# The last quarter of the experts' down product in three passes, and the copy and store of y moved behind the next slot's up roundings, in a streaming mixture-of-experts step

## Chip, cores and metric

One core of one Trainium2 chip. The time is device microseconds from one launch to its end. The kernel before takes 806.66 us (median of 3 runs, 806.48 to 807.0).

## What is computed

A trunk of one layer over 640 tokens (512 of a prompt, 8 groups of 16 of running streams) with 1024 channels: stick-breaking attention, then a mixture of 16 experts, then a final norm. The change lies in the mixture of experts and in the router ahead of it.

```
def _grouped_moe(h, router_w, router_bias, w_gate, w_up, w_down):
    t = h.reshape(-1, D_MODEL)
    s = jax.nn.sigmoid((t @ router_w).astype(jnp.float32))
    ...
    for e in range(N_EXPERTS):
        he = jax.nn.silu(t @ w_gate[e]) * (t @ w_up[e])
        out = out + gates[:, e:e + 1] * (he @ w_down[e])
```

`w_gate` and `w_up` are 1024 x 512, `w_down` is 512 x 1024, all fp32.

## The kernel before

The attention stage fills about the first half of the time and is not touched. The router then sorts each token's two copies into **slots** of 128 rows, each slot of one expert: here 18 of them, numbered 0 to 17 (m = 16; slots 1 to 16 are the turns of a hardware loop over j, the first and the last slot are written out). Nothing schedules the instructions: each engine runs its own list in the order in which it is written, and waits on counting semaphores.

**Three passes.** An fp32 product is formed from parts: for each operand a rounded part (`hi`, type fp32r) and the remainder (`lo`). TensorE adds hi x hi, hi x lo and lo x hi. ScalarE makes the rounded part of the weights by a copy (`hi_unit`, L521), VectorE the remainder by a subtraction (`lo_unit`, L525), both in **units** of 128 x 1024 in a ring of four places, `w_hi` and `w_lo`. TensorE counts `unit_used` up when it has read a unit, and ScalarE waits for that before it fills the place again. `hi_ready` and `lo_ready` count the filled ones. A slot uses 11 units: 4 of the gate weights, 4 of the up weights, and 3 of the down weights (`KS = 3`, `WUNITS = 2 * RING + KS`). The fourth quarter of the down product is done in plain fp32, from the raw weights in `exp_w` and from the unsplit fourth quarter of `hidT`.

**One turn j of the loop:**
- TensorE: `half_in(j, 0)` (gate product into bank 0 of `z`), `turn_hid(j - 1)` and `next_slot(j)` (transposes of the previous slot's `hid` and of the next slot's rows), `half_in(j, 1)` (up product, bank 1), `split_out(j)` (down product of slot j - 1, banks 2 and 3, which ends with `down_ready`). The loop's turn begins with the gate product; the prediction counts a slot from one `turn_hid` to the next.
- ScalarE: a small Sigmoid on `zero_a` (L777), `this_up` (4 up roundings, each behind the gate unit whose place it takes; then Sigmoid of the gate product into `sig`, L731, behind the whole gate product), `last_down` (rounds `hidT`, L738, then 3 down units), `next_x_hi` (L748), `next_gate` (4 gate units of the next slot), and `keep_y(j - 1)` (L766: waits for `down_ready`, copies y out of banks 2 and 3 into `y_slot`, waits for the copy, issues the store into `slots_out`, L769).
- VectorE: 4 up remainders, the fourth quarter of `hidT` as a copy (L1005) and the remainder of the others (L1006), `gate_by_sig` (L1017: `sig` times the gate product, so that sigmoid becomes silu), 3 down remainders, `keep_hid` (L1023), `x_slotT_lo` (L983), 4 gate remainders of the next slot.
- SP: the loads of the weights of an expert two ahead, gate, up and down separately, each when the old weights are used up; for down that is `down_ready`.

Ahead of the blocks above, `slot_expert` and `slot_fetched` (L529, L532) read from the table `slot_tab` which expert the slot has and which count of loads it must wait for. Such a read is an instruction of the engine's own queue.

After the loop `keep_y(m)` and the last slot are written out; POOL gathers the rows of y back to the tokens, and a last selection product with `last_pick` adds the last slot. In the router ScalarE takes exp of the negated logits (L693), and VectorE adds one and takes the reciprocal.

Of the kernel before, what the change touches and what calls it, by code (L numbers as in the profile page):

```python
# [13 lines left out]
ALU = mybir.AluOpType  # L14
# [37 lines left out]
def build(nc, io, ctx):  # L52
# [152 lines left out]
    sb("h2_tok_end", [P, NT * D - 2 * D - 2 * FE - KF * P - NT * P])  # L205
# [4 lines left out]
    KS = 3  # L210
    WUNITS = 2 * RING + KS
# [24 lines left out]
    hidT_hi = nc.alloc_sbuf_tensor_at("hidT_hi", [P, KS, P], F32R, offset=tmp_at, align_bytes=32)  # L236
    hidT_lo = nc.alloc_sbuf_tensor_at("hidT_lo", [P, KS, P], F32R, offset=tmp_at + 4 * KS * P, align_bytes=32)
# [96 lines left out]
    last_down_loaded = sem("last_down_loaded")  # L334
# [41 lines left out]
    sig_step = sem("sig_step")  # L376
# [28 lines left out]
    def phase_b_sync(sp):  # L405
# [69 lines left out]
        sp.wait_ge(lo_ready, units_before(m) + 2 * RING + KS)  # L475
        sp.nop(nofuse=True)
        sp.wait_ge(exp_loaded[2], 16 * (m + 1))
        sp.nop(nofuse=True)
        load_down(sp, *before, range(0, KS), exp_loaded[2])
        sp.wait_ge(down_ready, m)  # L480
        sp.nop(nofuse=True)
        load_down(sp, *before, range(KS, KF), last_down_loaded)
# [21 lines left out]
    def load_down(sp, e, cond, ks, done):  # L504

        dst = exp_w[:, bass.ds(e % 2, 1), 8192 + ks[0] * D:8192 + ks[0] * D + len(ks) * D].rearrange("p b (k f) -> p b k f", f=D)
        src = io["exp_w_down"][0].rearrange("e (p k) f -> p e k f", p=P)
        sp.dma_start(dst, src[:, bass.ds(e, 1), ks[0]:ks[0] + len(ks)], cond=cond).then_inc(done, 16)

    def units_before(j):  # L510


        return 0 if isinstance(j, int) and j == 0 else j * WUNITS - KS
# [115 lines left out]
    def phase_b_act(act):  # L629
# [63 lines left out]
        act.activation(s_e[:, :, :], fill_ps[:, 0, 0:NT * NE].rearrange("p (t e) -> p t e", e=NE), ACT.Exp,  # L693
                       scale=-1.0).then_inc(sig_exp, 1)
# [13 lines left out]
        m = act.value_load(slot_tab[0:1, TAB_N:TAB_N + 1], min_val=NE - 2, max_val=MAX_SLOTS - 2)  # L708
        act.wait_ge(table_set, 1)
        act.activation(zero_a[:, :], eps1[:, :], ACT.Sigmoid).then_inc(table_set, 1)  # L710
        act.wait_ge(table_set, 2)
# [3 lines left out]
        def this_up(j):  # L715

            if isinstance(j, int):
# [9 lines left out]
            if isinstance(j, int):  # L727
# [23 lines left out]
        def next_gate(j, us=range(RING)):  # L751
# [3 lines left out]
            for u in us:  # L755
                if isinstance(j, int):
                    act.wait_ge(unit_used, RING + u + 1)
                else:
                    act.wait_ge(unit_used, units_before(j) + 2 * RING + min(u + 1, KS))
                hi_unit(act, b, u)  # L760

        def keep_y(j):

            act.wait_ge(down_ready, j + 1)
# [10 lines left out]
        with act.Fori(1, m + 1) as j:  # L775
            act.wait_ge(table_set, j + 1)
            act.activation(zero_a[:, :], eps1[:, :], ACT.Sigmoid).then_inc(table_set, 1)  # L777
# [5 lines left out]
        act.wait_ge(table_set, m + 2)  # L783
        act.activation(zero_a[:, :], eps1[:, :], ACT.Sigmoid).then_inc(table_set, 1)
        b = slot_expert(act, m + 1) % 2
        act.wait_ge(exp_loaded[1], slot_fetched(act, m + 1))
        for u in range(RING):
            act.wait_ge(unit_used, units_before(m + 1) + u + 1)
            hi_unit(act, b, RING + u)
            if u == 1:  # L790
                keep_y(m)
        act.wait_ge(unit_used, units_before(m + 1) + RING)
        act.wait_ge(hid_ready, m + 2)
        act.activation(sig[:, :], zb(0), ACT.Sigmoid).then_inc(gate_sig, 1)
        act.wait_ge(pick_turned, 1)
        act.activation(last_pick_T[:, :], turned_pick, ACT.Copy).then_inc(pick_kept, 1)
        act.wait_ge(table_set, m + 3)
        act.activation(zero_a[:, :], eps1[:, :], ACT.Sqrt).then_inc(table_set, 1)
        act.wait_ge(down_ready, m + 2)
# [42 lines left out]
    def phase_b_dve(dve):  # L842
# [44 lines left out]
        step(dve.tensor_scalar_add(s_e[:, :, :], s_e[:, :, :], 1.0))  # L887
        step(dve.reciprocal(s_e[:, :, :], s_e[:, :, :]))
# [112 lines left out]
        def keep_split_hidT(j):  # L1001

            whole = fill_ps[:, 0, :].rearrange("p (k c) -> p k c", c=P)
            dve.wait_ge(hidT_hi_ready, j + 1)
            dve.tensor_copy(hidT[:, KS:KF, :], whole[:, KS:KF, :])  # L1005
            dve.tensor_tensor(hidT_lo[:, :, :], whole[:, 0:KS, :], hidT_hi[:, :, :].bitcast(F32),  # L1006
                              ALU.subtract).then_inc(hidT_kept, 1)
# [27 lines left out]
        gate_by_sig(0)  # L1035
# [50 lines left out]
        gate_by_sig(m + 1)  # L1086
# [9 lines left out]
        dve.wait_ge(down_ready, m + 2)  # L1096
# [72 lines left out]
    def phase_b_pe(pe):  # L1169
# [141 lines left out]
        def split_out(j):  # L1311

            b = slot_expert(pe, j - 1) % 2
            pe.wait_ge(exp_loaded[2], slot_fetched(pe, j - 1))
            pe.wait_ge(y_slot_kept, j)
            pe.wait_ge(hidT_kept, j)
            for k in range(KS):
                pe.wait_ge(lo_ready, units_before(j) + 2 * RING + k + 1)
                for c in range(2):
# [3 lines left out]
                    mm = acc(zb(2 + c), hidT_lo[:, k, :], w_hi[:, k, cols])  # L1323
# [49 lines left out]
        pe.wait_ge(last_down_loaded, 16)  # L1373
# [635 lines left out]
```

## Time and profile before

| | |
|---|---|
| median of the runs | 806.66 us |
| profiled execution: its time, its span | 809.8 us, 808.0 us |
| TensorE matmuls busy | 755.4 us, 93% |
| TensorE weight loads busy | 568.8 us, 70% |
| VectorE busy | 559.0 us, 69% |
| ScalarE busy | 417.8 us, 52% |
| GpSimd busy | 67.5 us, 8% |
| DMA, mean over the span | 265 GB/s |

The busy shares are means over stages that have different limits. The loop runs from about 450 to 748 us, and what decides there is read from the timeline of a slot: when each engine starts a step, and what it waited for. A matmul's length in the timeline reaches beyond the start of the next one, since they are pipelined; the distance between starts is what a matmul costs.

### The profile page before, as it was taken

The page shows a single profiled execution, that of the slowest core. Times are in us where ns is not written, and L with a number is a line of the kernel's source. Part 1 is how long each engine was busy: PE and PEld are TensorE (multiplying, and loading weights), DVE is VectorE, ACT ScalarE, POOL GpSimd, SP SyncE. Part 2 cuts the span into 40 slices and gives each one's busy share as a digit, 9 for nine tenths or more (in the row PEclk, how much of TensorE's full clock was granted, in tenths as well). Part 3 has the DMA queues.
Part 4 walks back from the last instruction along what each step waited for, and adds up shares of the span by engine and source line. Part 5 has one row for each costly group of instructions (what it writes and reads, how often), then busy time and mean ns, then how long its engine had stood idle before and what let it go on. Part 6 is the DMA issues. An engine that isn't in the chain of part 4 may idle for free.

```text
span 808.0 us, 13378 instructions
## 1 busy us (share of the span) xinstructions
PE 755.4 (93%) x4212; PEld 568.8 (70%) x4213; DVE 559.0 (69%) x735; ACT 417.8 (52%) x487; POOL 67.5 (8%) x95
## 2 busy tenths in 40 slices
PE   2899999999999999699988899999999999999987
PEld 0467878778787877478855677777778777777632
DVE  0295573846557373965668878888878888888587
ACT  5333242333414233823445677777777777777503
POOL 3000000000000001620006700000000000000140
PEclk9889999999999999899989999999999999999989
DMA  8946295957849595510088898587999999997563
GB/s 312 351 148 196 97 342 154 348 152 269 251 174 354 145 343 200 172 31 1 1 329 347 332 381 330 230 337 286 380 393 388 400 392 396 409 397 260 193 234 130
DMA packets 95996, 213.85 MB, mean 265 GB/s; under 512 B 4635, under 2 KB 55899, under 8 KB 89828
## 3 DMA queue, kind: packets, MB, share of 16 engines
q1 hardware_dynamic: 90644, 194.16, 66.0%
q0 software_dynamic: 2880, 10.49, 3.5%
q10 hardware_dynamic: 2448, 8.91, 2.7%
q8 instruction: 13, 0.21, 0.1%
q14 instruction: 11, 0.08, 0.0%
HBM read 181.56 MB, written 44.56 MB: 280 GB/s over the span
## 4 chain that ended last, share of the span: by engine, by line
PE 82%; DVE 7%; DMA 4%; issue 2%; ACT 2%; POOL 1%; ACTq 1%; SPq 0%; DVEq 0%; POOLq 0%
PE z L1171 37%; PE fill_ps L1878 20%; PE z L1878 7%; PE z L1135 5%; DMA ada_w<-in_ada_w 2%; PE z L1919 2%; PE z L1270 2%; PE z L1790 2%; PE fill_ps L1796 2%; PE fill_ps L1171 1%; POOL slots_in L558 1%; PE fill_ps L1135 1%; PE fill_ps L1303 1%; PE fill_ps L1790 1%; DVE o_lo L1720 1%
## 5 line engine op out<-in xcount | busy, mean ns | idle before, releaser
L525 DVE TENSOR_TENSOR w_lo<-exp_w,w_hi 128x1024 fp32r<-128x1024 f32 x192 | 223.2, 1217 | 51.7 <-ACT w_hi L521 51.5
L521 ACT ACTIVATE w_hi<-exp_w 128x1024 fp32r (+1 forms) x192 | 196.1, 1055 | 57.2 <-PE z L1171 40.8
L1171 PE MATMUL z<-w_hi,x_slotT_hi 128*128 128x512 f32 x288 | 122.1, 424 | 3.3 <-ACT x_slotT_hi L748 1.3
L1171 PE MATMUL z<-w_lo,x_slotT_hi 128*128 128x512 f32 x288 | 113.4, 394 | 0.0
L1171 PE MATMUL z<-w_hi,x_slotT_lo 128*128 128x512 f32 x288 | 90.7, 396 | 0.1
L1878 PE MATMUL fill_ps<-h_hi,wp_hi 128*128 128x512 f32 x192 | 77.6, 404 | 1.5 <-DVE h_lo L1660 1.5
L1878 PE MATMUL fill_ps<-h_lo,wp_hi 128*128 128x512 f32 x192 | 77.1, 402 | 0.0
L1878 PE MATMUL fill_ps<-h_hi,wp_lo 128*128 128x512 f32 x192 | 76.6, 399 | 0.0
L1594 ACT ACTIVATE ew_w<-z 128x1536 f32<-128x1536 f32 x16 | 22.5, 1452 | 89.5 <-PE z L1919 89.5
L1171 PEld LDWEIGHTS z<-w_hi,x_slotT_hi 128*128 128x128 f32 x288 | 54.2, 188 | 20.5 <-issue 5.5
L1171 PEld LDWEIGHTS z<-w_lo,x_slotT_hi 128*128 128x128 f32 x288 | 54.2, 188 | 14.9 <-issue 3.8
L1728 DVE TENSOR_TENSOR_SCAN ew_a<-ew_a,zeros 128x256 f32<-128x256 f32 (+3 forms) x80 | 56.0, 774 | 11.7 <-ACT ew_a L1586 11.7
L1171 PEld LDWEIGHTS z<-w_hi,x_slotT_lo 128*128 128x128 f32 x288 | 53.9, 188 | 13.4 <-DVE x_slotT_lo L963 0.5
L1171 PE MATMUL z<-exp_w,hidT 128*128 x96 | 47.2, 626 | 1.0 <-DVE hidT L1012 1.0
L1878 PEld LDWEIGHTS fill_ps<-h_hi,wp_hi 128*128 128x128 f32 x192 | 36.6, 190 | 12.6 <-DVE h_lo L1660 3.3
L812 POOL TENSOR_TENSOR wo_lo<-ada_w,wo_hi 128x512 fp32r<-128x512 f32 x8 | 15.9, 2014 | 319.4 <-ACT wo_hi L1575 319.4
L1878 PEld LDWEIGHTS fill_ps<-h_hi,wp_lo 128*128 128x128 f32 x192 | 36.6, 191 | 8.0
L1878 PEld LDWEIGHTS fill_ps<-h_lo,wp_hi 128*128 128x128 f32 x192 | 36.7, 191 | 7.6
L1551 ACT ACTIVATE wp_hi<-w_pair 128x1024 fp32r<-128x1024 f32 x24 | 24.7, 1057 | 27.4 <-DMA w_pair<-in_sb_w_qkv 27.2
L1171 PE MATMUL z<-w_hi,hidT_hi 128*128 128x512 f32 x96 | 38.3, 399 | 0.0
L1171 PE MATMUL z<-w_hi,hidT_lo 128*128 128x512 f32 x96 | 38.0, 396 | 0.0
L1171 PE MATMUL z<-w_lo,hidT_hi 128*128 128x512 f32 x96 | 37.8, 394 | 0.0
(328 smaller groups left out, 1247.7 us busy)
## 6 DMA issues: line engine op xcount, KB each, us to landing
exp_w<-in_exp_w_gate SPq DMA_DIRECT2D x18, 2048.0 KB
exp_w<-in_exp_w_up SPq DMA_DIRECT2D x18, 2048.0 KB
exp_w<-in_exp_w_down SPq DMA_DIRECT2D x17, 2048.0 KB
ada_w<-in_ada_w SPq DMA_DIRECT2D x12, 2048.0 KB, 11.4
slots_in<-zeros SPq DMA_DIRECT2D x7, 2048.0 KB, 13.0
w_pair<-in_sb_w_qkv SPq DMA_DIRECT2D x24, 512.0 KB, 5.3
slots_out<-y_slot ACTq DMA_DIRECT2D x17, 512.0 KB, 9.9
x_slot<-slots_in SPq DMA_DIRECT2D x16, 512.0 KB, 9.9
```

The source lines that it names most:

```text
L521: act.activation(w_hi[:, u % RING, :].unsqueeze(1), raw_unit(b, u), ACT.Copy).then_inc(hi_ready, 1)
L525: dve.tensor_tensor(w_lo[:, u % RING, :].unsqueeze(1), raw_unit(b, u), w_hi[:, u % RING, :].bitcast(F32).unsqueeze(1), ALU.subtract).then_ ...
L1135: return pe.matmul(proj_ps(q), lhsT, rhs, start=start, stop=stop, skip_group_check=True)
L1171: return pe.matmul(out, lhsT, rhs, start=start, stop=stop, skip_group_check=True)
L1270: mm = pe.transpose(z[:, 2048 + k * P:2048 + (k + 1) * P], src[:, :].rearrange("p (c k) -> p k c", k=KD)[:, k, :], ident[:, :])
L1551: act.activation(wp_hi[:, c], w_pair[:, c], ACT.Copy).then_inc(wp_hi_ready, 1)
L1594: act.activation(ew_w[:, a], z[:, a], ACT.Copy).then_inc(wT_kept, 1)
L1728: ins = dve.tensor_tensor_scan(backwards(ew_a, first, n), backwards(ew_a, first, n), zeros[:, 0:n], 1.0, ALU.mult, ALU.add)
L1790: mm = pe.matmul(out[CW * g:CW * g + CW, :], c_T[:, k, :], src[:, k, :], start=(k < NG4), stop=(k >= NG4), skip_group_check=True)
L1796: mm = pe.transpose(out[:, i * P:(i + 1) * P], s, ident[:, :])
L1878: return pe.matmul(out, lhsT, rhs, start=start, stop=stop, skip_group_check=True)
L1919: mm = pe.transpose(z[:, h * ZH + dst:h * ZH + dst + P], ew_t[:, h * ZH + src:h * ZH + src + P], ident[:, :])
```

## The change

- The fourth quarter of the down product goes through the ring as well: 12 units a slot (`WUNITS = 3 * RING`), `hidT` is rounded and split whole, and the plain fp32 part of `split_out` is gone, with its reads of the slot table and its `down_ready`.
- `keep_y` leaves the end of the turn: in turn j, from j = 2 on, `keep_y(j - 2)` stands behind the up roundings and the activation of slot j, ahead of `last_down(j)`. Turn 1 is written out ahead of the loop; `keep_y(m - 1)` follows the loop.
- Silu is one activation; `gate_by_sig` and the small Sigmoids are gone. The router's sigmoid is one activation too.
- The down load waits for the last down remainder (`lo_ready`) instead of the product's end; the last down load is no longer in two pieces.

```diff
-    KS = 3
-    WUNITS = 2 * RING + KS
+    WUNITS = 3 * RING
...
-            sp.wait_ge(down_ready, j)
-            sp.nop(nofuse=True)
+            sp.wait_ge(lo_ready, units_before(j) + 3 * RING)
             fetch_over(2, j - 1, *before)
...
-        act.activation(s_e[:, :, :], fill_ps[:, 0, 0:NT * NE].rearrange("p (t e) -> p t e", e=NE), ACT.Exp,
-                       scale=-1.0).then_inc(sig_exp, 1)
+        act.activation(s_e[:, :, :], fill_ps[:, 0, 0:NT * NE].rearrange("p (t e) -> p t e", e=NE),
+                       ACT.Sigmoid).then_inc(sig_exp, 1)
...
-            act.activation(sig[:, :], zb(0), ACT.Sigmoid).then_inc(gate_sig, 1)
+            act.activation(sig[:, :], zb(0), ACT.Silu).then_inc(gate_sig, 1)
...
-            act.activation(hidT_hi[:, :, :], fill_ps[:, 0, 0:KS * P].rearrange("p (k c) -> p k c", c=P),
+            act.activation(hidT_hi[:, :, :], fill_ps[:, 0, :].rearrange("p (k c) -> p k c", c=P),
                            ACT.Copy).then_inc(hidT_hi_ready, 1)
-            for u in range(KS):
+            for u in range(RING):
...
-        with act.Fori(1, m + 1) as j:
-            act.wait_ge(table_set, j + 1)
-            act.activation(zero_a[:, :], eps1[:, :], ACT.Sigmoid).then_inc(table_set, 1)
+        this_up(1)
+        last_down(1)
+        next_x_hi(1)
+        next_gate(1)
+        with act.Fori(2, m + 1) as j:
             this_up(j)
+            keep_y(j - 2)
             last_down(j)
             next_x_hi(j)
             next_gate(j)
-            keep_y(j - 1)
...
-        step(dve.tensor_scalar_add(s_e[:, :, :], s_e[:, :, :], 1.0))
-        step(dve.reciprocal(s_e[:, :, :], s_e[:, :, :]))
...
             keep_split_hidT(j - 1)
-            gate_by_sig(j)
-            rest_of_down(j, range(KS))
+            rest_of_down(j, range(RING))
             keep_hid(j)
...
-            for k in range(KS, KF):
-                for c in range(2):
-                    mm = acc(zb(2 + c), hidT[:, k, :],
-                             exp_w[:, bass.ds(b, 1), 8192 + k * D + c * 512:8192 + k * D + (c + 1) * 512], stop=(k == KF - 1))
-            mm.then_inc(down_ready, 1)
```

TensorE at the end of the down product, before (`ISA` rows compute addresses):

```order
L1171 MATMUL z<-w_hi,hidT_lo 128x512
L1171 ISA
L1171 MATMUL z<-exp_w,hidT 128x512
L1171 ISA
L1171 MATMUL z<-exp_w,hidT 128x512
L1353 ISA
L1353 COMPARE_AND_BRANCH
```

and now:

```order
L1145 MATMUL z<-w_hi,hidT_hi 128x512
L1145 MATMUL z<-w_lo,hidT_hi 128x512
L1145 MATMUL z<-w_hi,hidT_lo 128x512
L1320 ISA
L1320 COMPARE_AND_BRANCH
```

The two fp32 products from the raw weights have become six of the three-pass form (two times the three rows shown).

ScalarE between the activation on the gate product and the rounding of `hidT`, before (`TENSOR_LOAD` reads a word of the slot table):

```order
L731 ACTIVATE sig<-z 128x512
L529 ISA
L529 TENSOR_LOAD slot_tab
L529 ISA x2
L532 ISA
L532 TENSOR_LOAD slot_tab
L532 ISA x2
L738 ACTIVATE hidT_hi<-fill_ps 128x384
```

and now, from the first row behind the activation (L714) on:

```order
L750 ISA
L751 REGISTER_ALU
L752 ACTIVATE y_slot<-z 128x1024
L755 ISA
L755 DMA slots_out<-y_slot 128x1024
L513 ISA
L513 TENSOR_LOAD slot_tab
L513 ISA x2
L516 ISA
L516 TENSOR_LOAD slot_tab
L516 ISA x2
L721 ACTIVATE hidT_hi<-fill_ps 128x512
```

The copy of y and its store have come from the end of the turn to this place, ahead of the two reads.

VectorE from the last up remainder to the first down remainder, before:

```order
L1005 COPY hidT<-fill_ps 128x128
L1006 TENSOR_TENSOR hidT_lo<-fill_ps,hidT_hi 128x384
L1016 REGISTER_ALU
L1017 TENSOR_TENSOR sig<-sig,z 128x512
L529 ISA
L529 TENSOR_LOAD slot_tab
L529 ISA x2
L998 REGISTER_ALU
L525 ISA
L525 TENSOR_TENSOR w_lo<-exp_w,w_hi 128x1024
```

and now:

```order
L988 TENSOR_TENSOR hidT_lo<-fill_ps,hidT_hi 128x512
L513 ISA
L513 TENSOR_LOAD slot_tab
L513 ISA x2
L982 REGISTER_ALU
L509 ISA
L509 TENSOR_TENSOR w_lo<-exp_w,w_hi 128x1024
```

The copy and the product with the gate are gone, and a fourth down remainder follows further on.

## Rows read from the trace of the kernel before

**Rows 1.** Timeline of TensorE, one slot: start, length (us), instruction, count, idle before.
```profile
588.02 0.64 PE L1303 MATMUL fill_ps<-ident,hid 128*128 128x128 f32 x4
...
589.31 0.47 PE L1171 MATMUL z<-w_hi,x_slotT_hi 128*128 128x512 f32 x1
...
594.96 0.39 PE L1171 MATMUL z<-w_hi,hidT_hi 128*128 128x512 f32 x1
...
599.16 1.88 PE L1171 MATMUL z<-exp_w,hidT 128*128 x4
...
601.11 0.40 PE L1171 MATMUL z<-w_lo,x_slotT_hi 128*128 128x512 f32 x1
...
606.46 0.64 PE L1303 MATMUL fill_ps<-ident,hid 128*128 128x128 f32 x4
```

**Rows 2.** Timeline of ScalarE (ACT, ACTq its queue) in the same slot.
```profile
590.15 0.57 ACT L731 ACTIVATE sig<-z 128x512 f32<-128x512 f32 x1
590.62 0.47 ACT L738 ACTIVATE hidT_hi<-fill_ps 128x384 fp32r<-128x384 f32 x1
591.12 1.06 ACT L521 ACTIVATE w_hi<-exp_w 128x1024 fp32r x1
...
601.37 1.00 ACT L766 ACTIVATE y_slot<-z 128x1024 f32<-128x1024 f32 x1
602.58 0.35 ACTq L769 DMA_DIRECT2D slots_out<-y_slot  x1
603.29 0.20 ACT L777 ACTIVATE zero_a<-eps 128x1 f32<-128x1 f32 x1 [0.92 <-ACT y_slot L766]
604.91 3.90 ACT L521 ACTIVATE w_hi<-exp_w 128x1024 fp32r x4 [1.42 <-DMA exp_w<-in_exp_w_up]
```

**Rows 3.** Timeline of VectorE (DVE) in the same slot.
```profile
592.85 0.67 DVE L1017 TENSOR_TENSOR sig<-sig,z 128x512 f32<-128x512 f32 x1
593.44 3.49 DVE L525 TENSOR_TENSOR w_lo<-exp_w,w_hi 128x1024 fp32r<-128x1024 f32 x3
596.85 0.68 DVE L1023 TENSOR_TENSOR hid<-sig,z 128x512 f32<-128x512 f32 x1
597.44 1.21 DVE L983 TENSOR_TENSOR x_slotT_lo<-z,x_slotT_hi 128x1024 fp32r<-128x1024 f32 x1
598.58 4.62 DVE L525 TENSOR_TENSOR w_lo<-exp_w,w_hi 128x1024 fp32r<-128x1024 f32 x4
606.20 2.36 DVE L525 TENSOR_TENSOR w_lo<-exp_w,w_hi 128x1024 fp32r<-128x1024 f32 x2 [3.01 <-ACT w_hi L521]
```

**Rows 4.** Timeline of TensorE: `turn_hid` of the first and the last turn.
```profile
457.76 0.63 PE L1303 MATMUL fill_ps<-ident,hid 128*128 128x128 f32 x4
...
735.76 0.41 PE L1303 MATMUL fill_ps<-ident,hid 128*128 128x128 f32 x2
```

**Rows 5.** Timeline of ScalarE in the first turn: last up rounding, Sigmoid.
```profile
458.05 1.06 ACT L521 ACTIVATE w_hi<-exp_w 128x1024 fp32r x1 [0.34 <-PE z L1171]
459.02 0.58 ACT L731 ACTIVATE sig<-z 128x512 f32<-128x512 f32 x1
```

**Rows 6.** Lines L529, L532 on ScalarE's queue, 594 to 598: ns, start.
```profile
L529 ACTq FUSED_REGOPS  x2: 43/98/152, 595.2 to 595.5; - x2
...
L532 ACTq SEQ_ASSERT  x1: 18/18/18, 596.3 to 596.3; - x1
```

**Rows 7.** Timeline of TensorE in the router, behind the products of `gate2`.
```profile
421.45 0.18 PE L1171 MATMUL fill_ps<-chosen_b,before_b 128*128 128x16 bf16 x1 [0.16 <-DVE chosen_b L913]
```

**Rows 8.** Timeline of VectorE, then TensorE, in the last two slots.
```profile
766.24 0.68 DVE L1017 TENSOR_TENSOR sig<-sig,z 128x512 f32<-128x512 f32 x1
766.84 1.28 DVE L1056 SCALAR_TENSOR_TENSOR exp_w<-exp_w,gates,gate 128x1024 f32<-128x1024 f32 x1
...
752.20 7.03 PE L1171 MATMUL z<-exp_w,hidT 128*128 x16
...
771.70 10.12 PE L1171 MATMUL z<-exp_w,hidT 128*128 x16 [1.04 <-DVE hidT L1012]
```

**Rows 9.** Window 772 to 775: length, TensorE busy, granted clock, DMA share, GB/s.
```profile
772.00:775.00 3.00, 3.00 (x4) 0.50 0.92 329
```

More of the change, by code:

```diff
@@ L204, in build @@
     last_pick_T = sb("last_pick_T", [P, NT * P])
-    sb("h2_tok_end", [P, NT * D - 2 * D - 2 * FE - KF * P - NT * P])
+    hidT_lo = sb("hidT_lo", [P, KF, P], F32R)
+    sb("h2_tok_end", [P, NT * D - 2 * D - 2 * FE - 2 * KF * P - NT * P])
     x_slotT_hi = sb("x_slotT_hi", [P, KD, P], F32R)
@@ L234, in build @@
     g_ffn = tmp
-    hidT_hi = nc.alloc_sbuf_tensor_at("hidT_hi", [P, KS, P], F32R, offset=tmp_at, align_bytes=32)
-    hidT_lo = nc.alloc_sbuf_tensor_at("hidT_lo", [P, KS, P], F32R, offset=tmp_at + 4 * KS * P, align_bytes=32)
+    hidT_hi = nc.alloc_sbuf_tensor_at("hidT_hi", [P, KF, P], F32R, offset=tmp_at, align_bytes=32)
     ZIN = -(-(MAX_SLOTS + 1) // (NPAIR - 1))
@@ L467, in phase_b_sync @@
             fetch_over(1, j, *now)
-            sp.wait_ge(down_ready, j)
-            sp.nop(nofuse=True)
+            sp.wait_ge(lo_ready, units_before(j) + 3 * RING)
             fetch_over(2, j - 1, *before)
         before = next_of(m, -1)
[L475 to L482, printed above, removed]
+        sp.wait_ge(lo_ready, units_before(m) + 3 * RING)
+        fetch_over(2, m - 1, *before)
         sp.wait_ge(x_slot_loaded, 16 * m)
@@ L502, in load_expert @@
         sp.dma_start(dst, src[:, bass.ds(e, 1)], **more).then_inc(exp_loaded[i], 16)
[L504 to L508, printed above, removed]
     def units_before(j):
[L513 removed]
+        return 0 if isinstance(j, int) and j == 0 else j * WUNITS - RING
     def raw_unit(b, u):
@@ L681, in phase_b_act @@
         act.wait_ge(std2_ready, NT)
-        act.activation(zero_a[:, :], eps1[:, :], ACT.Exp).then_inc(table_set, 1)
+        act.activation(zero_a[:, :], eps1[:, :], ACT.Sigmoid).then_inc(table_set, 1)
         keep_h2T(3)
@@ L715, in this_up @@
         def this_up(j):
-            if isinstance(j, int):
+            if isinstance(j, int) and j == 0:
                 b = 0
@@ L726, in this_up @@
             act.wait_ge(unit_used, units_before(j) + RING)
-            if isinstance(j, int):
+            if isinstance(j, int) and j == 0:
                 act.wait_ge(scattered, 16 * 2 * NT)
@@ L755, in next_gate, with keep_y @@
             for u in us:
-                if isinstance(j, int):
+                if isinstance(j, int) and j == 0:
                     act.wait_ge(unit_used, RING + u + 1)
                 else:
-                    act.wait_ge(unit_used, units_before(j) + 2 * RING + min(u + 1, KS))
+                    act.wait_ge(unit_used, units_before(j) + 2 * RING + u + 1)
                 hi_unit(act, b, u)
-        def keep_y(j):
-            act.wait_ge(down_ready, j + 1)
+        def keep_y(j, last=False):
+            if last:
+                act.wait_ge(down_ready, 1)
+            else:
+                act.wait_ge(unit_used, units_before(j + 1) + 3 * RING)
             act.wait_ge(y_slot_stored, 16 * (j + 1))
@@ L781, in phase_b_act @@
             next_gate(j)
-            keep_y(j - 1)
-        act.wait_ge(table_set, m + 2)
-        act.activation(zero_a[:, :], eps1[:, :], ACT.Sigmoid).then_inc(table_set, 1)
+        keep_y(m - 1)
         b = slot_expert(act, m + 1) % 2
@@ L790, in phase_b_act @@
             if u == 1:
-                keep_y(m)
+                keep_y(m, last=True)
         act.wait_ge(unit_used, units_before(m + 1) + RING)
         act.wait_ge(hid_ready, m + 2)
-        act.activation(sig[:, :], zb(0), ACT.Sigmoid).then_inc(gate_sig, 1)
+        act.activation(sig[:, :], zb(0), ACT.Silu).then_inc(gate_sig, 1)
         act.wait_ge(pick_turned, 1)
         act.activation(last_pick_T[:, :], turned_pick, ACT.Copy).then_inc(pick_kept, 1)
-        act.wait_ge(table_set, m + 3)
-        act.activation(zero_a[:, :], eps1[:, :], ACT.Sqrt).then_inc(table_set, 1)
-        act.wait_ge(down_ready, m + 2)
+        act.preload_act_table(ACT.Sqrt)
+        act.wait_ge(down_ready, 2)
         act.wait_ge(y_slot_stored, 16 * (m + 2))
@@ L1001, in keep_split_hidT @@
         def keep_split_hidT(j):
-            whole = fill_ps[:, 0, :].rearrange("p (k c) -> p k c", c=P)
             dve.wait_ge(hidT_hi_ready, j + 1)
-            dve.tensor_copy(hidT[:, KS:KF, :], whole[:, KS:KF, :])
-            dve.tensor_tensor(hidT_lo[:, :, :], whole[:, 0:KS, :], hidT_hi[:, :, :].bitcast(F32),
-                              ALU.subtract).then_inc(hidT_kept, 1)
+            dve.tensor_tensor(hidT_lo[:, :, :], fill_ps[:, 0, :].rearrange("p (k c) -> p k c", c=P),
+                              hidT_hi[:, :, :].bitcast(F32), ALU.subtract).then_inc(hidT_kept, 1)
         def keep_hidT(j):
@@ L1311, in split_out @@
         def split_out(j):
-            b = slot_expert(pe, j - 1) % 2
-            pe.wait_ge(exp_loaded[2], slot_fetched(pe, j - 1))
             pe.wait_ge(y_slot_kept, j)
             pe.wait_ge(hidT_kept, j)
-            for k in range(KS):
+            for k in range(KF):
                 pe.wait_ge(lo_ready, units_before(j) + 2 * RING + k + 1)
```

19 lines of the change are left out of this document (5 added, 14 removed).

## The prediction

> **What bounds the kernel now.** I read the page first for the share of each engine, then the timeline of one slot of the expert loop on TensorE, ScalarE and VectorE in turn, because the change lies in that loop. The TensorE rows [rows 1] run from one turn of `hid` (588.02) to the next (606.46) without a wait: 1.29 us of transposes, 5.65 us of up product (589.31 to 594.96), 4.20 us for three quarters of the down product in three passes (to 599.16), 1.72 us for the last quarter as plain fp32, and 5.58 us of gate product. The fp32 quarter ends one matmul (0.23 us) before the row at 601.11, so at 600.88; the gate's 24 matmuls are (606.46 - 601.11) x 24/23. The sum is 18.44 us, and TensorE is the bound: over the 15 slots from 457.76 to 735.76 [rows 4] a slot takes 278.00 / 15 = 18.53 us.
>
> What matters next is how much cover the other two engines have. Call G the moment at which `turn_hid` starts (588.02). ScalarE writes `hidT_hi` at G + 2.60 [rows 2], VectorE starts the first down remainder at G + 5.42 [rows 3] and ends it, 1.22 us later, at G + 6.64; TensorE wants it at G + 6.94. The cover is 0.3 us. The first gate remainder ends at 598.58 + 1.22 = 599.80 and is wanted at 600.88: cover 1.1 us. So a step put on ScalarE between the end of the gate product and the first down rounding is paid after 0.3 us, and one more remainder on VectorE ahead of the next gate product is paid after 1.1 us. The change does both.
>
> **TensorE's own gain.** Six matmuls of the three-pass form take 4.20 / 3 = 1.40 us, the two fp32 ones 1.72 us [rows 1]: 0.32 us less in each of the 16 loop slots, 5.1 us. If TensorE stayed the bound a slot would be 18.12 us.
>
> **The copy and store of y, moved.** Before, ScalarE copies y at the slot's end, behind the gate roundings, issues the store, and reads the two table words for the next slot [rows 2]. There the delay was partly free, since the four up roundings then ran one behind the other until TensorE needed them. Now these steps stand between the activation on the gate product and the rounding of `hidT`. The activation cannot start before the gate product has ended. In the first loop slot, where no copy stands ahead of the up roundings, the last of them starts at G + 0.29 and the sigmoid at G + 1.26, with G = 457.76 [rows 4, 5]; the new order gives this in each slot. From there, all relative to G:
> - the copy starts 0.47 behind the activation (590.15 to 590.62 [rows 2]): 1.73;
> - the store is issued 1.21 behind the copy's start (601.37 to 602.58): 2.94. It waits for the end of the copy, and ScalarE's queue behind it waits too;
> - its issue takes 0.35, and then the queue reads the expert and the load count of the previous slot. Two such reads take 1.1 us from first to last row where nothing holds them up [rows 6], so `hidT_hi` starts at 4.4 at the earliest. The nearest whole pattern, store to first rounding in the old order, is 604.91 - 602.58 = 2.33 us, with a branch and a small activation in it: 5.27 at the latest. I take 4.70, nearer to the early end because the new place has neither;
> - the first down rounding follows 0.50 later (590.62 to 591.12): 5.20. VectorE's first remainder starts 1.29 behind a rounding's start (604.91 to 606.20 [rows 3]): 6.49.
>
> From here VectorE works without a break, for each rounding it needs comes sooner than it gets there (the next gate's first one, behind three more roundings and `x_slotT_hi` at about 1.0 each, 1.1 of reads and its own 1.06, ends near 11.3 and is wanted at 12.5). Four remainders at 1.14 each (three from 593.44 to 596.85), `hid` 0.59, `x_slotT_lo` 1.14, and the first gate remainder 1.22 give 7.50: 13.99. The hand-over to TensorE I take as 0.2, near the 0.23 between ScalarE and VectorE (606.20 less 604.91 + 1.06). The gate product starts at 14.19 and ends 5.58 later: a slot of **19.77 us**. In TensorE's terms: it waits 0.97 us ahead of the down product (6.49 + 1.22 + 0.2 = 7.91 against 6.94) and 0.68 us ahead of the gate product (14.19 against 7.91 + 5.60). 18.12 + 0.97 + 0.68 = 19.77. With `hidT_hi` at 4.4 a slot is 19.5, with 5.27 it is 20.34.
>
> The store of slot j - 2 goes into slots 2 to 16. Slots 2 to 15 each run from one G to the next: 14 x (19.77 - 18.53) = +17.4. In slot 16 the wait ahead of the down product is paid and the fp32 quarter saved, 0.97 - 0.32 = +0.65; the wait ahead of its gate product lies beside the five transposes of `last_pick`. Slot 1 has no copy and comes out level. The loop: **+18.0 us**.
>
> The Trainium skill, "Perfetto Trace Analysis", section "Identifying the Most-Contended Engine", says to optimize the engine with the highest occupancy first, which here is TensorE; by that alone the sum would be -5.1 us in the loop. The rows above speak against it: the cover of the engines beside it is 0.3 us and 1.1 us.
>
> **Silu in one activation.** VectorE loses a 0.59 us product (592.85 to 593.44 [rows 3]). It stands before the first down remainder, where VectorE will now wait for ScalarE, so in the loop it is worth nothing. The program's lists show no table load inside the loop in either version. The wider `hidT_lo` (512 columns for 384 and a copy of 128) lies in the same wait.
>
> **Sigmoid in the router.** Two VectorE steps go. But `chosen_b` kept TensorE waiting only 0.16 us behind its eight products of `gate2` [rows 7]: -0.16.
>
> **Down loads.** They are issued when the last down remainder is written, at about G + 11.0, instead of at the product's end. Nothing behind them on SP's queue gets later, and no load is waited for in the slots read, so 0. The last one, now whole, is issued some 25 us before its product (771.70 [rows 8]): 0.
>
> **Tail.** The product with the sigmoid (766.24 to 766.84 [rows 8]) stood in VectorE's chain to the last `hid`, for which TensorE waited: -0.60. With that wait shorter TensorE's clock may not fall: it stood at 0.50 (1.2 of 2.4 GHz) from 772 to 775 [rows 9], and the 16 records of the last down product took 10.12 us where the same 16 took 7.03 [rows 8]. That is 0 to -3.1 us; the wait does not go away, so I take 0 and keep the rest for the range.
>
> **Sum.** 18.0 - 0.16 - 0.60 = +17.3. Against the profiled execution, 809.8 us (span 808.0), that is 827.1; it lies 3.1 above the median of the runs, 806.66, to which the forecast is carried over: **824.0 us**.
>
> **Rivals.**
> - *TensorE stays the bound* (the reads run ahead, the copy costs nothing): -5.1 - 0.76 gives 800.8, faster. It decides if `hidT_hi` starts before about G + 2.9. Against it: the store's issue waits for the copy, and the reads stand behind it in one queue. This is the skill's rule as above. Chance 0.04.
> - *The copy is hidden but the fourth remainder is not.* From the end of the up product: 0.29 to the last down rounding, 1.29 to its remainder, 1.14, 0.59, 1.14, 1.22, 0.2 = 5.87 against 5.60 of product. Slots of 18.39: 15 x -0.14 - 0.76 gives 803.8, faster. Chance 0.05.
> - *Between*: half of the delay is hidden, a slot is within 0.15 us of 18.53, and the time within 0.2% of before. Chance 0.03.
> - *The clock falls in the loop.* Two waits a slot could bring what the tail shows. At the tail's 3.1 us a slot: 14 x 3.1 = 43 more, 867. Against it: each wait is followed by more than 5 us of dense product. The Trainium skill, "TensorE: Matmul & The Clock Gate", section "What's actually happening", says that the slow state is the default and activity lifts it; the tail agrees. Chance 0.04.
> - The forecast's mechanism: 0.84.
>
> **Range.** Early end: 14 x (19.5 - 18.53) + 0.35 - 0.76 - 3.1 = +10, 817. Late end: 14 x (20.34 - 18.53) + 1.2 - 0.76 = +25.8, 832. I widen both a little for reads that vary between slots: 812 to 836. What lies outside is the first three rivals, the clock, and some of the forecast's own tails. A measurement here tells 0.2% (1.6 us) from no change. Faster 0.09, within 0.2% 0.03, slower 0.88.
>
> **What would show it.** Right: slots of about 19.8 us; the copy of y between the activation and `hidT_hi`, with `hidT_hi` near G + 4.7; TensorE waiting on VectorE's `w_lo` about 1 us ahead of each down product and 0.7 us ahead of each gate product; VectorE busy without a break from the first down remainder to the last gate remainder. Wrong: `hidT_hi` before G + 3, or slots near 18.1 or 18.4 us; the router or the tail moving by more than the terms above; table loads in the loop; a granted clock under 1.00 there.

## The result and the profile after

The changed kernel takes 824.07 us (median of 4 runs, 822.93 to 825.66); the kernel before took 806.83 us beside it (806.48 to 808.33). The ratio is 1.021 with a 95% interval of 1.0195 to 1.0226. The forecast was 824.0 us, slower by 17.3 us; measured are 17.2 us.

The profiled execution of after has a span of 823.9 us (825.66 us as a run), that of before 808.0 us. TensorE's busy share is 92%, against 93% before, so the first part of the page hardly shows the loss. One slot does. TensorE of after, from one turn of `hid` to the next (G = 595.06), `turn_hid` and the matmuls that follow a wait; it answers to [rows 1]:

```profile
595.06 0.64 PE L1277 MATMUL fill_ps<-ident,hid 128*128 128x128 f32 x4
...
602.77 0.50 PE L1145 MATMUL z<-w_hi,hidT_hi 128*128 128x512 f32 x1 [0.61 <-DVE w_lo L509]
...
609.04 0.50 PE L1145 MATMUL z<-w_hi,x_slotT_hi 128*128 128x512 f32 x1 [0.42 <-DVE w_lo L509]
...
614.74 0.64 PE L1277 MATMUL fill_ps<-ident,hid 128*128 128x128 f32 x4
```

The slot is 19.68 us. There is one wait ahead of the down product and one ahead of the gate product, both for VectorE's `w_lo`. Before there was none. (The idle time shown is shorter than what is lost, because the ends of matmuls are modelled. By starts, the down product comes 602.77 - 595.06 = 7.71 us behind G, where 6.94 was possible, and the gate product 6.27 us behind the down product, where 5.60 was.)

ScalarE and its queue in the same slot; it answers to [rows 2]:

```profile
595.35 1.06 ACT L505 ACTIVATE w_hi<-exp_w 128x1024 fp32r x1 [0.33 <-PE z L1145]
596.31 0.58 ACT L714 ACTIVATE sig<-z 128x512 f32<-128x512 f32 x1
596.79 1.02 ACT L752 ACTIVATE y_slot<-z 128x1024 f32<-128x1024 f32 x1
598.04 0.36 ACTq L755 DMA_DIRECT2D slots_out<-y_slot  x1
599.72 0.60 ACT L721 ACTIVATE hidT_hi<-fill_ps 128x512 fp32r<-128x512 f32 x1 [1.92 <-issue]
600.22 3.89 ACT L505 ACTIVATE w_hi<-exp_w 128x1024 fp32r x4
```

Between the end of the y copy and `hidT_hi` ScalarE computes nothing for 1.92 us. "issue" is the profile's word for idle time that it can put down to no wait; here ScalarE's own queue was busy: it waits for the copy, issues the store (598.04), and reads two table words (598.5 and 599.1). VectorE behind it; it answers to [rows 3]:

```profile
600.36 0.69 DVE L988 TENSOR_TENSOR hidT_lo<-fill_ps,hidT_hi 128x512 fp32r<-128x512 f32 x1 [2.58 <-ACT hidT_hi L721]
601.49 4.63 DVE L509 TENSOR_TENSOR w_lo<-exp_w,w_hi 128x1024 fp32r<-128x1024 f32 x4 [0.45 <-ACT w_hi L505]
606.04 0.68 DVE L1000 TENSOR_TENSOR hid<-sig,z 128x512 f32<-128x512 f32 x1
606.64 1.22 DVE L967 TENSOR_TENSOR x_slotT_lo<-z,x_slotT_hi 128x1024 fp32r<-128x1024 f32 x1
607.77 6.90 DVE L509 TENSOR_TENSOR w_lo<-exp_w,w_hi 128x1024 fp32r<-128x1024 f32 x6
```

VectorE stands idle for 2.58 us and then works from 601.49 without a gap until the last remainder of the gate. The waits of the loop (470 to 750: total us, times, longest), summed over the slots:

```profile
DVE hidT_lo L988 <- ACT hidT_hi L721: 37.0, 14, 3.2
PEld z L1145 <- DVE w_lo L509: 27.9, 29, 1.7
ACT hidT_hi L721 <- issue: 27.7, 14, 2.5
PE z L1145 <- DVE w_lo L509: 15.4, 28, 1.2
```

The row of 735.76 in [rows 4] holds only the last two of the four transposes of that `turn_hid`. The whole group in the trace of before begins 0.23 us earlier:

```profile
735.53 0.64 PE L1303 MATMUL fill_ps<-ident,hid 128*128 128x128 f32 x4
```

So the 15 slots of before take 277.77 us, 18.52 us each. The difference of the spans, 15.9 us, by stretches between `turn_hid` rows: up to slot 1 +0.26 (458.02 against 457.76); slots 1 to 15 from 277.77 to 294.60, +16.83; slot 16 from 13.41 to 14.53, +1.12; from there to the end from 59.06 to 56.75, -2.31.

### The profile page after: what moved, and what is told of

Its sections match the earlier page's. It is cut to its first block, busy times and chain, and to the rows that moved or that the text cites. A ratio compares the mean times of both kernels' runs of the same rounds, so it can differ in the third digit from the quotient of the medians.

```text
span 823.9 us, 13331 instructions
## 1 busy us (share of the span) xinstructions
PE 753.9 (92%) x4244; PEld 571.2 (69%) x4245; DVE 569.0 (69%) x715; ACT 431.3 (52%) x484; POOL 67.4 (8%) x95
## 4 chain that ended last, share of the span: by engine, by line
PE 57%; DVE 11%; ACT 9%; DMA 8%; issue 8%; ACTq 4%; POOL 1%; DVEq 1%; SPq 0%; POOLq 0%
PE fill_ps L1844 20%; PE z L1145 15%; PE z L1844 7%; PE z L1109 5%; ACT w_hi L505 4%; DMA exp_w<-in_exp_w_gate 4%; DVE w_lo L509 3%; DMA ada_w<-in_ada_w 2%; PE z L1885 2%; PE z L1756 2%; PE fill_ps L1762 2%; ACTq L516 1%; ACT y_slot L752 1%; ACTq L513 1%; PE fill_ps L1145 1%
## 5 line engine op out<-in xcount | busy, mean ns | idle before, releaser
L509 DVE TENSOR_TENSOR w_lo<-exp_w,w_hi 128x1024 fp32r<-128x1024 f32 x208 | 242.9, 1222 | 18.0 <-ACT w_hi L505 17.6
L505 ACT ACTIVATE w_hi<-exp_w 128x1024 fp32r (+1 forms) x208 | 214.3, 1056 | 49.6 <-PE z L1145 47.2
L1145 PE MATMUL z<-w_hi,x_slotT_hi 128*128 128x512 f32 x288 | 117.5, 408 | 8.6 <-DVE w_lo L509 6.2
L1145 PE MATMUL z<-w_hi,hidT_hi 128*128 128x512 f32 x128 | 52.2, 408 | 10.7 <-DVE w_lo L509 10.7
L1145 PE MATMUL z<-w_hi,hidT_lo 128*128 128x512 f32 x128 | 50.6, 395 | 0.0
L1145 PE MATMUL z<-w_lo,hidT_hi 128*128 128x512 f32 x128 | 50.4, 394 | 0.0
L1145 PEld LDWEIGHTS z<-w_hi,hidT_hi 128*128 128x128 f32 x128 | 24.0, 188 | 22.2 <-DVE w_lo L509 17.3
```

The source lines that it names most:

```text
L505: act.activation(w_hi[:, u % RING, :].unsqueeze(1), raw_unit(b, u), ACT.Copy).then_inc(hi_ready, 1)
L509: dve.tensor_tensor(w_lo[:, u % RING, :].unsqueeze(1), raw_unit(b, u), w_hi[:, u % RING, :].bitcast(F32).unsqueeze(1), ALU.subtract).then_ ...
L1145: return pe.matmul(out, lhsT, rhs, start=start, stop=stop, skip_group_check=True)
```

## The experiments

The theory: 3 us of steps ahead of `hidT_hi` (y copy, store, two reads) eat the cover of 0.3 us and make the first wait; the fourth remainder on VectorE makes the second. The main rival: three passes with 12 units, and the earlier down loads that go with them, cost the time wherever the copy stands.

**The move alone, in the kernel before.** Turn 1 is written out ahead of the loop, as in the change.

```diff
...
             this_up(j)
+            keep_y(j - 2)
             last_down(j)
             next_x_hi(j)
             next_gate(j)
-            keep_y(j - 1)
...
```

> The kernel before with one part of the change alone: the copy and store of y stand behind the following slot's up roundings. Eleven units, the fp32 quarter, Sigmoid and its product stay. Theory: hidT_hi at about G + 4.7, TensorE waits 0.97 us ahead of the down product, no wait ahead of the gate product, slots of 18.53 + 0.97 = 19.5 us: 806.8 + 15 x 0.97 = about 821 us. Rival (three passes with 12 units make the cost): level with before, 807 us.

Measured: 820.74 us (ratio to before 1.0172, 1.0144 to 1.02). ScalarE in a slot with G = 572.88, then the one wait of TensorE in it:

```profile
574.61 1.02 ACT L766 ACTIVATE y_slot<-z 128x1024 f32<-128x1024 f32 x1
575.86 0.37 ACTq L769 DMA_DIRECT2D slots_out<-y_slot  x1
577.57 0.49 ACT L738 ACTIVATE hidT_hi<-fill_ps 128x384 fp32r<-128x384 f32 x1 [1.94 <-issue]
```

```profile
580.63 0.50 PE L1178 MATMUL z<-w_hi,hidT_hi 128*128 128x512 f32 x1 [0.66 <-DVE w_lo L525]
```

`hidT_hi` at G + 4.69, a wait ahead of the down product and none ahead of the gate product, slots of 19.35 us. The move alone costs 14 of the 17 us, as expected. The rival falls as the main cause.

**The move undone, in the changed kernel.** Copy and store at the turn's end, all else as after.

```diff
...
             this_up(j)
-            keep_y(j - 2)
             last_down(j)
             next_x_hi(j)
             next_gate(j)
+            keep_y(j - 1)
```

> The changed kernel with one thing undone: the copy and store of y stand at the turn's end again, behind the gate roundings. Three passes, 12 units and Silu stay. Theory (the steps ahead of hidT_hi make the first wait, and the fourth remainder alone costs 0.27 us): hidT_hi at about G + 3.0, no wait of TensorE ahead of the down product, slots of about 18.39 us against 19.74 in the changed kernel, so 14 x -1.35 and -1.0 in slot 16: about 804 us. Rival (three passes with 12 units, or the earlier down loads, cost it, wherever the copy stands): slots stay near 19.5 and the time near 820.

Measured: 816.07 us (1.0116, 1.0087 to 1.0144), slots of 18.75 to 19.79, mean 19.17. Both expectations missed: the time lies between the 804 us of the theory and the 820 us of the rival, and without the move the rest of the change still costs 9 us. TensorE no longer waits ahead of the down product, but ahead of the up product. Its rows with a wait from one up product to the next, then ScalarE's rows between them, then VectorE's:

```profile
573.61 0.50 PE L1145 MATMUL z<-w_hi,x_slotT_hi 128*128 128x512 f32 x1 [0.30 <-DVE w_lo L509]
...
592.80 0.50 PE L1145 MATMUL z<-w_hi,x_slotT_hi 128*128 128x512 f32 x1 [0.58 <-DVE w_lo L509]
```

```profile
585.19 1.06 ACT L505 ACTIVATE w_hi<-exp_w 128x1024 fp32r x1 [0.34 <-PE z L1145]
586.15 1.01 ACT L752 ACTIVATE y_slot<-z 128x1024 f32<-128x1024 f32 x1
587.44 0.35 ACTq L755 DMA_DIRECT2D slots_out<-y_slot  x1
590.24 3.90 ACT L505 ACTIVATE w_hi<-exp_w 128x1024 fp32r x4 [3.08 <-PE z L1145]
```

```profile
591.52 4.63 DVE L509 TENSOR_TENSOR w_lo<-exp_w,w_hi 128x1024 fp32r<-128x1024 f32 x4 [3.15 <-ACT w_hi L505]
```

This is a loop of its own: from the up product (573.61) 11.58 us of up and down product to the fourth gate rounding, which with 12 units needs the whole down product to be over; then 0.96 to the copy, 1.29 to the store, 2.80 to the first up rounding, 1.28 to its remainder, 1.28 to the next up product: 19.19 us. With 11 units the fourth gate rounding came free with the third quarter of the down product (in the slot of [rows 2] it starts at about 600.4, ahead of the product's end at 600.88), and only the copy waited for its end. So the copy cannot stay at the turn's end for nothing once there are 12 units, which neither the forecast nor its second rival had seen.

**Is it the loads?** With the copy at the end the DMA share is 0.96 to 0.99 in windows of 30 us from 560 on, so I suspected the memory. Loads inside the loop at half of their bytes:

```diff
...
-        sp.dma_start(dst, src[:, bass.ds(e, 1)], **more).then_inc(exp_loaded[i], 16)
+            n = (KD, KD, KF)[i] // 2
+            sp.dma_start(dst[:, :, 0:n], src[:, bass.ds(e, 1), 0:n], **more).then_inc(exp_loaded[i], 16)
```

> The kernel of e1 (copy of y at the turn's end again), and every expert load inside the loop moves only half of its bytes, so the second half of each weight tile keeps older weights. Theory formed on e1 (the engines could do 18.39 us, but 7.3 MB of loads and stores a slot come at some 384 GB/s, and the up roundings wait for the up load): with half the loads the first up roundings start on time, slots fall from 19.17 to about 18.4 us, 816.1 - 14 x 0.78 = about 805 us. Rival (three passes with 12 units need 19.2 us on the engines): slots stay at 19.2, 816 us.

> The changed kernel itself with every expert load inside the loop at half of its bytes (the second half of each weight tile keeps older weights). Theory (its 19.74 us a slot are the two waits on VectorE's remainders behind the late hidT_hi, and no load): slots stay at 19.7, 823 to 824 us. Rival (part of the change's cost is the memory's): slots fall by 0.3 us or more, under 820 us.

Measured: 814.32 us (1.0073, 1.0049 to 1.0098) with the copy at the end, slots still at 19.06; and 825.5 us (1.0214, 1.0182 to 1.0247) for the changed kernel, not less than its 824.07. The bytes of the loads are no part of what the change costs, and my theory on the copy at the end falls too: its loop of 19.2 us above stays with half of them.

**The down load late.** Copy at the turn's end, down load at the end of the down product as before the change:

```diff
-            sp.wait_ge(lo_ready, units_before(j) + 3 * RING)
+            sp.wait_ge(unit_used, units_before(j) + 3 * RING)
             fetch_over(2, j - 1, *before)
...
```

> The kernel of e1, and the down load is issued at the end of the down product again, as before the change, instead of behind the last down remainder some 2 us earlier. All bytes are loaded. Theory (in e1 the sum of the bytes limits, not their order): slots stay near 19.2 us, 815 to 817 us. Rival (the earlier down load takes the room of the up load, which is wanted first): up roundings on time, slots of 18.4 to 18.6, about 806 us.

Measured: 808.63 us (1.0008, 0.9992 to 1.0025). Ten of the fourteen slots take 18.55 to 18.61, four 18.76 to 19.36. The expected 815 to 817 us missed, and the rival came nearer; its reason, room for the up load, is not shown, since half of the bytes freed more room and gained less. So the place of that load does matter for the copy at the end, though not by bytes. ScalarE's read of a table word behind the store, as the row of its line shows it (ns: shortest, median, longest; start), first with half the loads and the early down load, then with the late one:

```profile
L517 ACTq TENSOR_LOAD <-slot_tab x1: 668/668/668, 606.7 to 606.7; - x1
```

```profile
L513 ACTq TENSOR_LOAD <-slot_tab x1: 278/278/278, 605.5 to 605.5; - x1
```

The store lies 2.68 us ahead of the first up rounding in the first (605.87 to 608.55) and 2.20 us in the second (604.72 to 606.92), which is the 0.48 us by which the quiet slots differ (19.06 and 18.58). In the first the two reads (606.7 and 607.7) lie on either side of the issue of SP's gate load (607.35), in the second that came 1.8 us or more behind their starts. What stretches a read is not settled: in other kernels of this study long reads fall beside other steps.

**The reads moved ahead.** Copy and store in their new place, the two words read at the turn's start:

```diff
...
+            words = down_words(j)
             this_up(j)
             keep_y(j - 2)
-            last_down(j)
+            last_down(j, words)
```

> The changed kernel with the copy and store of y in their new place, but the two table words of the down product are read at the turn's start, ahead of the up roundings, instead of behind the store. Theory (what costs is the sum of the steps ahead of hidT_hi, and the cover is 0.3 us): hidT_hi right behind the store's issue at G + 3.4, first remainder at G + 5.1, TensorE fed at 6.5 against 6.94 wanted: no wait ahead of the down product, slots of 18.4 us, about 804 to 805 us. Rival (the copy itself, or the store's wait for it, is the price and the reads are free): hidT_hi at G + 4.2 or later, slots above 19.2, 816 us or more.

Measured: 809.55 us (1.0029, 1.0008 to 1.005). In eight quiet slots `hidT_hi` comes at G + 3.43 to 3.50 and a slot takes 18.42 to 18.56 us, as the theory has it. One took 18.71 and five 18.8 to 19.5, so the expected 804 to 805 us missed. In the longest (G = 494.28) the four up roundings began late behind four reads in a row, at G - 2.3 instead of G - 2.8, and ran on into the activation; `hidT_hi` came at G + 3.67 and TensorE waited twice, as in the changed kernel.

**The store moved behind.** The copy stays in its new place; only its store, with the wait for the copy, goes behind the four down roundings:

```diff
...
-            keep_y(j - 2)
+            keep_y(j - 2, store=False)
             last_down(j)
+            store_y(j - 2)
```

> The changed kernel with the copy of y in its new place, but its store is issued behind the four down roundings instead of right behind the copy, so that the queue's two reads run beside the copy. Theory (any step taken out of the 3 us ahead of hidT_hi brings the cover of 0.3 us back): hidT_hi at the copy's end, G + 3.0, no wait ahead of the down product, quiet slots of 18.4 us and some longer ones as in e2: 804 to 808 us. Rival (the copy itself is the price): slots above 19.2, 816 us or more.

Measured: **800.87 us** (0.9924, 0.9907 to 0.9941), 23 us under the changed kernel and 3 us under what was expected. ScalarE in a slot with G = 583.77, and one read of its queue:

```profile
585.02 0.58 ACT L714 ACTIVATE sig<-z 128x512 f32<-128x512 f32 x1
585.50 1.02 ACT L758 ACTIVATE y_slot<-z 128x1024 f32<-128x1024 f32 x1
586.40 0.60 ACT L721 ACTIVATE hidT_hi<-fill_ps 128x512 fp32r<-128x512 f32 x1
...
591.22 0.35 ACTq L731 DMA_DIRECT2D slots_out<-y_slot  x1
```

```profile
L516 ACTq TENSOR_LOAD <-slot_tab x1: 275/275/275, 585.0 to 585.0; - x1
```

`hidT_hi` starts at G + 2.63, right behind the copy. With no wait ahead of them, the reads run at 585.0, while the engine is still at the activation. The price of 2.03 us (4.66 less 2.63) was not the copy, but the store's wait for it, the store's issue and the reads behind them, in a queue that works in order. All fourteen slots take 18.23 to 18.33 us.

**`hid` later.** In the changed kernel behind the first gate remainder, then in the kernel of the late store behind the third:

```diff
-            keep_hid(j)
             keep_slotT(j + 1)
-            rest_of_gate(j + 1)
+            rest_of_gate(j + 1, range(1))
+            keep_hid(j)
+            rest_of_gate(j + 1, range(1, RING))
```

> The changed kernel with VectorE's order alone changed: hid (0.59 us) stands behind the first gate remainder instead of ahead of it. Theory (the second wait is VectorE's unbroken chain from the first down remainder to the first gate remainder): that chain is 6.92 us for 7.50, the gate product starts at G + 13.6, the first wait stays, slots of 19.19 us: 14 x -0.55, about 816.5 us. Rival (the second wait comes from ScalarE's roundings or from a load): no change, 824 us.

> The kernel of e6, and hid stands behind the third gate remainder on VectorE. Theory (engines alone): both waits of TensorE are gone, slots of 18.15 us, 824.1 - 14 x 1.6 - 1.3 = about 800 us, under the kernel before and under e8. Rival (the loads, which keep the DMA engines 98 to 99% busy in the loop of the kernel before at 18.44 us a slot, hold it): slots of 18.4 to 18.6, 804 to 807 us.

Measured for the first: 821.44 us (1.0171, 1.0143 to 1.0199), slots of 19.43 and not the expected 19.19. The wait ahead of the gate product is gone, but half of it comes back one unit later. TensorE's gate product, first matmuls of its units 1 and 2:

```profile
606.78 0.48 PE L1146 MATMUL z<-w_hi,x_slotT_hi 128*128 128x512 f32 x1
...
608.50 0.50 PE L1146 MATMUL z<-w_hi,x_slotT_hi 128*128 128x512 f32 x1
```

They lie 1.72 us apart, where a unit takes 1.40: `hid` now stands ahead of the second remainder. Behind the third one there is room. Measured for the second: 801.21 us (0.9918, 0.9902 to 0.9935), slots of 18.11 to 18.14, the 18.12 us that the forecast gave for TensorE alone. The loads do not hold it. The total is not better, since the last turn gives the gain back: the second `turn_hid` of slot 16 waits for the late `hid`. TensorE's `turn_hid` of one slot, of the next, and this one:

```profile
584.59 0.64 PE L1284 MATMUL fill_ps<-ident,hid 128*128 128x128 f32 x4
...
602.73 0.64 PE L1284 MATMUL fill_ps<-ident,hid 128*128 128x128 f32 x4
...
745.03 0.72 PE L1284 MATMUL fill_ps<-ident,hid 128*128 128x128 f32 x4 [2.17 <-DVE hid L1006]
```

The same kernel with the loads halved as above:

> The kernel of e15 with every expert load inside the loop at half of its bytes (the second half of each weight tile keeps older weights). If the loads hold e15: slots of 18.15 us here and a time 3 us or more under e15. If the engines hold it: the time of e15.

Measured: 803.47 us (0.9949, 0.9932 to 0.9965), not less than with all bytes. Slots are 18.10 to 18.36, and reads of 0.7 us and more stand in nearly every one where the kernel with all loads has few. Why, stays open.

**Last turn written out.** The kernel above with VectorE's last turn behind the loop, `hid` early in it:

```diff
-        with dve.Fori(1, m + 1) as j:
+        with dve.Fori(1, m) as j:
...
+        rest_of_up(m)
+        keep_split_hidT(m - 1)
+        rest_of_down(m, range(RING))
+        keep_hid(m)
+        keep_slotT(m + 1)
+        rest_of_gate(m + 1)
```

> The kernel of e15 with VectorE's last turn of the loop written out behind it, and in that turn hid stands ahead of the first gate remainder again (in e15 TensorE waited 2.17 us for it in slot 16, where only five transposes stand between). Theory: slots 2 to 15 stay at 18.13 us as in e15, slot 16 takes 13.06 us as in e6 instead of 15.42: 801.2 - 2.4 = about 799 us, the shortest of all. Rival (hid early in slot 16 delays its gate remainders, and the next product pays): 801 us.

Measured: 800.28 us (0.9906, 0.989 to 0.9922), the shortest here, level with 800.87 within the spread. The slots are 18.11 to 18.24 and slot 16 takes 13.08 us, as expected. The expected 799 us is missed by 1.3; in the tail of the profiled execution the last down product took 8.82 us for 7.13, 1.7 us more, at a lower clock (shown at the end).

**Silu and Sigmoid alone, in the kernel before.**

```diff
...
-            act.activation(sig[:, :], zb(0), ACT.Sigmoid).then_inc(gate_sig, 1)
+            act.activation(sig[:, :], zb(0), ACT.Silu).then_inc(gate_sig, 1)
...
-            gate_by_sig(j)
...
```

> The kernel before with only the activations changed: Silu in place of Sigmoid and its product on VectorE, Sigmoid in the router in place of Exp and two VectorE steps, the table loaded once. Eleven units, fp32 quarter, copy of y at the turn's end. Theory (the tail's gain of 2.3 us in the changed kernel comes from the shorter VectorE chain ahead of the last hid, which also keeps the clock up; it pays 0.9 us for another wait that this kernel lacks): slots stay at 18.44 to 18.53, router -0.2, tail about -3.2, together 803.4 us, under the kernel before. Rival (the tail's gain comes from the late copy of y or the whole last down load): only -0.76, 806 us.

Measured: 805.81 us (803.11 to 806.26; ratio 0.9971, 0.9955 to 0.9987). The medians differ by 1.1 us, near the rival; but four of the ten runs lie at 803.1 to 804.0 and six at 805.8 to 806.3, and the ratio stands for 2.3 us (1.0 to 3.6), between theory and rival. So this run does not decide between them. Its profiled execution (803.53) has slots of 18.44. TensorE's last `turn_hid` in the trace of before, then here the last `turn_hid` and the last down product, to be read against [rows 8]:

```profile
769.90 0.75 PE L1303 MATMUL fill_ps<-ident,hid 128*128 128x128 f32 x4 [1.62 <-DVE hid L1023]
```

```profile
765.94 0.75 PE L1287 MATMUL fill_ps<-ident,hid 128*128 128x128 f32 x4 [0.97 <-DVE hid L1010]
767.73 7.13 PE L1155 MATMUL z<-exp_w,hidT 128*128 x16 [1.04 <-DVE hidT L1004]
```

The wait is 0.65 us shorter (1.62 before) and the product 2.99 us shorter. In this execution the clock did not fall. Whether its fall belongs to the kernel before or to the one execution of it that was profiled, which lay 3.1 us above its median, is not shown: each kernel has one trace.

## Why the prediction was right, step by step

- **TensorE alone would take 18.12 us a slot**: right. With both waits gone the slots are 18.11 to 18.14.
- **The chain to `hidT_hi`**: 1.26, 1.73, 2.94 and 4.70 behind G were forecast for the activation, the copy, the store and `hidT_hi`; 1.25, 1.73, 2.98 and 4.66 were measured. Its split is now shown too: without the store's wait G + 2.63, without the reads G + 3.43.
- **First down rounding and remainder** at G + 5.20 and 6.49: 5.16 and 6.43. **VectorE unbroken for 7.50 us**: from 601.49 to the end of the first gate remainder (607.77, and 1.22 as in the forecast) are 7.50.
- **The hand-over to TensorE, 0.2**: too long. The down product starts 1.28 behind the start of the remainder that it waits for (601.49 to 602.77), the gate product 1.27 (607.77 to 609.04), so with 1.22 for the remainder the hand-over is about 0.05. The wait ahead of the down product is therefore 0.77 by starts, where 0.97 was forecast, and the one ahead of the gate product 0.67, for 0.68. A gate product that has waited takes 5.70 us (609.04 to 614.74) and not 5.58, which gives part of it back.
- **Slots of 19.77**: (752.62 - 476.26) / 14 = 19.74. The first of these took 20.27, behind a read of 0.85 us.
- **Down loads 0**: nothing speaks against it for this kernel, as half of the bytes left it no shorter, and in slots 3 to 15 the reads ahead of `hidT_hi` took 0.28 to 0.36 us, so none was long there. The place of the load was not varied by itself in it. With the copy at the turn's end 0 would have been wrong, by 7 us.
- **Clock in the loop**: 1.00 throughout. In each slot TensorE waits twice, and the clock does not fall. Two windows of after, one in the loop and one on the last down product (columns as in [rows 9], with the busy times of the other engines):

```profile
590.00:620.00 30.00, 28.97 (x136) 23.40 (x135) 23.77 (x22) 21.41 (x25) 0.00 (x0) 1.00 0.95 368
...
789.00:797.00 8.00, 7.13 (x16) 2.96 (x16) 7.65 (x7) 0.13 (x1) 6.09 (x6) 1.00 0.94 328
```

- **Silu worth nothing in the loop**: right, slots of 18.44 with it alone. **Router -0.16**: the stretches put up to slot 1 at +0.26, in which the run was already 0.5 us late ahead of the router, so about -0.24.
- **Slots 1 to 15 +17.4**: +16.83. **Slot 16 +0.65**: mis-sized, +1.12. Its `hidT_hi` came at G + 5.26 and not 4.70, because the queue's steps took 2.50 us there instead of 1.92 (one read took 0.89 us); TensorE's wait ahead of that down product is 1.20 by its row, for 0.61 in the slot above.
- **Tail -0.60, with 0 to -3.1 for the clock**: -2.31 between the profiled executions. The clock stayed up (1.00 from 789 to 797, where [rows 9] had 0.50), and the last down product took 7.13 us for 10.12, which is -2.99; the wait for the last `hid` is 0.85 for 1.62; and a new wait of 0.90 stands ahead of the product of slot 16. Without the product's 2.99 us the tail is 0.68 us longer, where 0.60 less was forecast:

```profile
771.49 7.13 PE L1145 MATMUL z<-exp_w,hidT 128*128 x16 [0.90 <-DVE hidT L994]
...
787.82 0.75 PE L1277 MATMUL fill_ps<-ident,hid 128*128 128x128 f32 x4 [0.85 <-DVE hid L1000]
789.62 7.13 PE L1145 MATMUL z<-exp_w,hidT 128*128 x16 [1.05 <-DVE hidT L994]
```

The mechanism and the loop were forecast as they came: slots 1 to 16 are 17.95 us longer, for 18.0. That the total agrees within 0.1 us is partly luck. The spans differ by 15.9 us with the clock's fall in before and would differ by 18.9 without it, and the medians, 17.2 us apart, lie between. The two profiled executions lie 3.1 and 1.6 us above their medians, and no trace shows how the clock went in the runs at the medians.

Of the rivals, "TensorE stays the bound" was given 800.8 us and the condition that `hidT_hi` starts before about G + 2.9. Moving the store fulfils it, G + 2.63, and gives 800.87. That this is the rival's number is chance: its slots were to be 18.12, and these are 18.25. They are nearer to the second rival's 18.39: the first gate remainder, which starts at 595.08 in the slot of G = 583.77, is still just late. With 0.05 for the hand-over that rival's own sum is 5.72 against 5.60, 18.24 a slot. The Trainium skill, "Perfetto Trace Analysis", section "Identifying the Most-Contended Engine", would have one optimize TensorE first. That holds in these runs once the two helpers' covers are kept: with them TensorE's cut shortens a slot from 18.44 to 18.13 us, without them a slot got 1.2 us longer.

## What to carry to other kernels

Before moving a step onto an engine's queue, list what the queue does behind it: a store that waits for a copy just issued stops every later read and rounding, and here that placement decided between 824 and 801 us. Cutting the busiest engine pays only as far as the others' slack reaches, so work out that slack per slot, loops that close over the turn's end included. A step that is put later on one engine must be checked one unit further on, and in the last turn, where nothing stands behind it to hide it.

## What the runs showed of the hardware

- Reads of a table word on ScalarE's queue run ahead of the engine where no wait stands in between: at 585.0 while the activation of 585.02 began. A word usually takes 0.28 us, but in the changed kernel with the copy at the turn's end at least one of the reads ahead of the up roundings was longer in every slot, 0.45 to 1.24 us.
- The clock of the tail is not set by the two waits alone. With waits of 0.85 and 1.05 us ahead of it the last down product ran at 1.00 (2.4 GHz) in after and with the late store. With the same two waits in the kernel with the last turn written out it took 8.82 us, and the window 763 to 768 shows a mean of 0.66: 0.50 (1.2 GHz) from 763.3 to 766.6 and 1.00 from 766.8 on. Why it differs is not shown. (The window's row has length, busy times of the engines, granted clock, DMA share and GB/s.)

```profile
761.48 0.75 PE L1290 MATMUL fill_ps<-ident,hid 128*128 128x128 f32 x4 [0.85 <-DVE hid L1006]
763.28 8.82 PE L1158 MATMUL z<-exp_w,hidT 128*128 x16 [1.05 <-DVE hidT L1000]
```

```profile
763.00:768.00 5.00, 4.72 (x7) 2.08 (x8) 4.70 (x4) 0.00 (x0) 3.80 (x4) 0.66 0.97 339
```

- A DMA share of 0.95 to 0.99 (before, from 560 to 730) did not mean that the loads were the bound: with all bytes loaded the slots still fell from 18.44 to 18.13 us, at a share of 0.98 to 1.00.
